# Both key-value groups' scores and values next to each other on TensorE in an attention phase

**Profile.** One profiled execution on the slowest core, in us unless ns is written; L12 is line 12 of the kernel. 1 busy time (PEld: TensorE's weight loads), 2 busy tenths in 40 slices (PEclk: granted clock), 3 DMA queues, 4 the chain that ended last, 5 costly groups with the idle time before them and its releaser, 6 DMA issues. The chain is left out here.

```text
span 3068.2 us, 36032 instructions
## 1 busy us (share of the span) xinstructions
PE 2684.5 (87%) x12550; PEld 2189.4 (71%) x12550; DVE 2081.9 (68%) x4465; ACT 706.3 (23%) x1943; POOL 1264.0 (41%) x1028
## 2 busy tenths in 40 slices
PE   4789879899999989999974976899999979999991
PEld 2644457788888868888852765788888868888881
DVE  2355347888888976666665246987888886666666
ACT  2334232124444410000003423113444420000000
POOL 0000000165556776655550000065456676566562
PEclk7879989999999999999986987999999989999996
DMA  7146013399999999999992213189999999999995
GB/s 290 63 183 269 33 43 141 110 410 358 349 366 409 403 383 409 409 409 409 409 410 97 95 42 111 63 338 382 351 352 401 409 398 398 409 409 409 409 409 222
DMA packets 242715, 917.84 MB, mean 299 GB/s; under 512 B 27088, under 2 KB 28144, under 8 KB 234992
## 3 DMA queue, kind: packets, MB, share of 16 engines
q0 software_dynamic: 147456, 536.94, 44.7%
q1 hardware_dynamic: 95088, 378.73, 32.1%
HBM read 909.27 MB, written 6.29 MB: 298 GB/s over the span
## 5 line engine op out<-in xcount | busy, mean ns | idle before, releaser
L1179 POOL DMA_INDIRECT all_xT<-in_u_rows,peer_eidx x280 | 357.9, 1278 | 1196.1 <-DVE peer_eidx L1393 993.2
L1190 PE MATMUL exp_out<-peer_hd,all_ring 128*128 128x256 f32 x2752 | 625.0, 383 | 30.4 <-SPq L1152 20.0
L1216 PE MATMUL exp_down<-peer_gates,all_ring 128*128 128x256 f32 x2720 | 613.7, 382 | 18.9 <-DMA all_ring<-in_peer_v 18.7
L1190 PEld LDWEIGHTS exp_out<-peer_hd,all_ring 128*128 128x128 f32 x2752 | 521.3, 192 | 111.2 <-SPq L1152 20.4
L1216 PEld LDWEIGHTS exp_down<-peer_gates,all_ring 128*128 128x128 f32 x2720 | 508.6, 190 | 114.2 <-DMA all_ring<-in_peer_v 48.1
L1475 DVE SCALAR_TENSOR_TENSOR peer_hs<-all_xT,peer_dots,peer_hs 128x1024 f32<-128x1024 f32 x226 | 290.4, 1285 | 146.2 <-DMA all_xT<-in_peer_v,peer_eidx 141.3
L1468 DVE CUSTOM_DVE_ANT_0 all_xT<-all_xT,peer_hs 128x1024 f32<-128x1024 f32 x280 | 340.1, 1221 | 53.2 <-DMA all_xT<-in_u_rows,peer_eidx 51.7
L1216 PE MATMUL exp_down<-peer_gates,spare_ring 128*128 128x256 f32 x1376 | 320.6, 387 | 37.8 <-DVE peer_gates L1448 27.9
L1179 POOL DMA_INDIRECT all_xT<-in_peer_v,peer_eidx x230 | 267.9, 1165 | 161.0 <-DVE peer_hs L1475 131.0
L1216 PEld LDWEIGHTS exp_down<-peer_gates,spare_ring 128*128 128x128 f32 x1376 | 260.5, 192 | 88.1 <-issue 28.6
L1190 PE MATMUL exp_out<-peer_hd,spare_ring 128*128 128x256 f32 x1344 | 305.3, 380 | 5.3 <-DMA spare_ring<-in_uT 5.2
(11 more groups left out here) (273 smaller groups left out, 3813.1 us busy)
## 6 DMA issues: line engine op xcount, KB each, us to landing
all_ring<-in_uT SPq DMA_DIRECT2D x172, 512.0 KB, 6.8
all_ring<-in_peer_v SPq DMA_DIRECT2D x170, 512.0 KB, 6.8
mix_raw<-in_ada_tiles SPq DMA_DIRECT2D x48, 1024.0 KB, 9.4
spare_ring<-in_peer_v SPq DMA_DIRECT2D x86, 512.0 KB, 6.8
spare_ring<-in_uT SPq DMA_DIRECT2D x84, 512.0 KB, 6.8
all_ring<-in_w_peer_q SPq DMA_DIRECT2D x22, 512.0 KB, 3.8
all_ring<-in_w_gs_in SPq DMA_DIRECT2D x16, 512.0 KB, 3.7
all_ring<-in_w_in SPq DMA_DIRECT2D x12, 512.0 KB, 3.8
```

The costliest lines, as they stand in the source:

```text
L1179: nc.gpsimd.indirect_dma_start(out=rows[j], out_offset=None, in_=table, in_offset=bass.IndirectOffsetOnAxis(ap=q.eidx[:, b, k:k + 1], axis ...
L1190: mm = nc.tensor.matmul(outs[:, c % 2, 0:DENSE], raw[c % R][:, k, :], hd[:, k, :], start=(k == 0), stop=(k == KD - 1))
L1216: mm = nc.tensor.matmul(dn[:, m, :], raw[at % R][:, m, :], gates[:, :, c, :], start=(c == 0 and m % 2 == 0), stop=(c == NKEYS - 1), skip_g ...
```

**Old kernel.**

- time, median of 3: 3062.24 us (3061.11 to 3067.47)
- profiled execution, its own time: 3070.08 us
- its span in the profile: 3068.2 us
- busy over the span: PE, DVE, ACT, POOL: 2684.5, 2081.9, 706.3, 1264.0 us
- first and last start of a local score matmul (L549): 167.2 and 329.1 us
- last start of a value matmul (L574): 340.7 us
- granted TensorE clock over the span: 0.937

**Computes.**

```python
def latent_window_attention(q, k, v, k_ctx, v_ctx, sink):
    ...
    s_loc = jnp.einsum("bnqhgd,bnkhd->bnhgqk", qb, kb).astype(jnp.float32) * scale
    s_loc = jnp.where(mask[None, :, None, None], s_loc, NEG_INF)
    s_ctx = jnp.einsum("bnqhgd,bchd->bnhgqc", qb, k_ctx).astype(jnp.float32) * scale
    ...
    m = jnp.maximum(jnp.maximum(s_loc.max(-1, keepdims=True), s_ctx.max(-1, keepdims=True)), sk)
    p_loc = jnp.exp(s_loc - m)
    p_ctx = jnp.exp(s_ctx - m)
    inv_den = 1.0 / (p_loc.sum(-1, keepdims=True) + p_ctx.sum(-1, keepdims=True) + jnp.exp(sk - m))
    o = (jnp.einsum("bnhgqk,bnkhd->bnqhgd", (p_loc * inv_den).astype(v.dtype), vb)
         + jnp.einsum("bnhgqc,bchd->bnqhgd", (p_ctx * inv_den).astype(v.dtype), v_ctx))
```

**Change tried.** The units go over n, then j, then g, so that two units in a row are the same head number of both groups. One call of `scores` now makes both groups' local scores in a row and then both groups' context scores; the two score buffers belong to the groups and a pair waits until both units of the pair before have left them. One call of `values` makes both groups' values of a block n, alternating between the groups; each group has one buffer of transposed probabilities where there were two for alternate sets of four. The high and low halves of the result are taken once for each n on 128 partitions, where it was twice on 64.

```diff
--- before.py
+++ after.py
@@ -509,7 +509,8 @@
                  "ohi", "olo", "dft")
         q = {x: r.sem(x) for x in names}
         block = r.block()
-        units = [(n, g, j) for n in range(NB) for g in range(KV_HEADS) for j in range(Q_PER_KV)]
+        units = [(n, g, j) for n in range(NB) for j in range(Q_PER_KV) for g in range(KV_HEADS)]
+        PER_N = KV_HEADS * Q_PER_KV
         steps = range(mods.STEPS * (mods.COUNT - mods.FIRST))
 
         def spans(n):
@@ -538,17 +539,19 @@
                 mm = nc.tensor.transpose(ps_t[:, b // 4, (b % 4) * P:(b % 4 + 1) * P], src, ident[:, :])
             mm.then_inc(q["vt"], 1)
 
-            def scores(u):
-                n, g, j = units[u]
-                if u >= 2:
-                    pe.wait_ge(q["sc"], u - 1)
-                    pe.wait_ge(q["ctx"], u - 1)
-                h = slice(g * 64, g * 64 + 64)
-                lhs = qkT[h, j, n * P:(n + 1) * P]
+            def scores(pair):
+                n, _, j = units[2 * pair]
+                if pair >= 1:
+                    pe.wait_ge(q["sc"], 2 * pair)
+                    pe.wait_ge(q["ctx"], 2 * pair)
                 first, width = spans(n)[0][0], len(spans(n)) * P
-                nc.tensor.matmul(ps_s[u % 2][:, 0, 0:width], lhs, qkT[h, 4, first * P:first * P + width],
-                                 start=True, stop=True)
-                nc.tensor.matmul(ps_s[u % 2][:, 1, 0:CTX], lhs, kcT[h, :], start=True, stop=True).then_inc(q["s"], 1)
+                heads = [slice(g * 64, g * 64 + 64) for g in range(KV_HEADS)]
+                for g, h in enumerate(heads):
+                    nc.tensor.matmul(ps_s[g][:, 0, 0:width], qkT[h, j, n * P:(n + 1) * P],
+                                     qkT[h, 4, first * P:first * P + width], start=True, stop=True)
+                for g, h in enumerate(heads):
+                    nc.tensor.matmul(ps_s[g][:, 1, 0:CTX], qkT[h, j, n * P:(n + 1) * P], kcT[h, :],
+                                     start=True, stop=True).then_inc(q["s"], 1)
 
             def turn(u):
                 n, g, j = units[u]
@@ -563,53 +566,48 @@
                                              prob[u % 2][:, b * P:(b + 1) * P], ident[:, :])
                 mm.then_inc(q["tr"], 1)
 
-            def values(u):
-                n, g, _ = units[u]
-                pe.wait_ge(q["pt"], u + 1)
-                w = u // Q_PER_KV
-                if w >= 1:
-                    pe.wait_ge(q["olo"], w)
+            def values(n):
+                pe.wait_ge(q["pt"], PER_N * (n + 1))
+                if n >= 1:
+                    pe.wait_ge(q["olo"], n)
                 blocks = [b for b, _ in spans(n)] + [NB + c for c in range(NCB)]
                 for i, b in enumerate(blocks):
-                    mm = nc.tensor.matmul(ps_o[g * 64:g * 64 + 64, :], v[:, b, g * 64:g * 64 + 64],
-                                          pT[w % 2][:, i, :, :].rearrange("p j n -> p (j n)"),
-                                          start=(i == 0), stop=(i == len(blocks) - 1))
+                    for g in range(KV_HEADS):
+                        mm = nc.tensor.matmul(ps_o[g * 64:g * 64 + 64, :], v[:, b, g * 64:g * 64 + 64],
+                                              pT[g][:, i, :, :].rearrange("p j n -> p (j n)"),
+                                              start=(i == 0), stop=(i == len(blocks) - 1))
                 mm.then_inc(q["pv"], 1)
 
             scores(0)
-            scores(1)
             for u in range(len(units)):
-                if u + 2 < len(units):
-                    scores(u + 2)
+                if u % 2 == 0 and u + 2 < len(units):
+                    scores(u // 2 + 1)
                 turn(u)
-                if u >= Q_PER_KV and u % Q_PER_KV == 0:
-
-                    values(u - 1)
+                if u >= PER_N and u % PER_N == 0:
+
+                    values(u // PER_N - 1)
                 if 1 <= u <= len(steps):
                     mods.multiply(pe, u - 1)
-            values(len(units) - 1)
+            values(NB - 1)
 
         def evacuate(act, u):
 
             n, g, j = units[u]
-            w = u // Q_PER_KV
             act.wait_ge(q["tr"], u + 1)
-            if j == 0 and w >= 2:
-                act.wait_ge(q["pv"], w - 1)
+            if j == 0 and n >= 1:
+                act.wait_ge(q["pv"], n)
             blocks = len(spans(n)) + NCB
             for b0, b1 in ((0, 4), (4, blocks)):
                 if b1 > b0:
-                    last = act.activation(pT[w % 2][:, b0:b1, j, :],
+                    last = act.activation(pT[g][:, b0:b1, j, :],
                                           ps_t[:, b0 // 4, 0:(b1 - b0) * P].rearrange("p (b n) -> p b n", n=P), ACT.Copy)
             last.then_inc(q["pt"], 1)
 
-        def high_half(act, w):
-
-            n, g, _ = units[w * Q_PER_KV]
-            act.wait_ge(q["pv"], w + 1)
-            hs = slice(g * 64, g * 64 + 64)
-            act.activation(hi[hs, 0:Q_PER_KV, n * P:(n + 1) * P],
-                           ps_o[hs, :].rearrange("p (j n) -> p j n", n=P), ACT.Copy).then_inc(q["ohi"], 1)
+        def high_half(act, n):
+
+            act.wait_ge(q["pv"], n + 1)
+            act.activation(hi[:, 0:Q_PER_KV, n * P:(n + 1) * P],
+                           ps_o[:, :].rearrange("p (j n) -> p j n", n=P), ACT.Copy).then_inc(q["ohi"], 1)
 
         @block.scalar
         def _(act):
@@ -639,12 +637,12 @@
                 exponentials(u)
                 if u >= 1:
                     evacuate(act, u - 1)
-                if u > Q_PER_KV and u % Q_PER_KV == 1:
-                    high_half(act, u // Q_PER_KV - 1)
+                if u > PER_N and u % PER_N == 1:
+                    high_half(act, u // PER_N - 1)
                 if 2 <= u <= len(steps) + 1:
                     mods.keep(act, u - 2)
             evacuate(act, len(units) - 1)
-            high_half(act, len(units) // Q_PER_KV - 1)
+            high_half(act, NB - 1)
 
         @block.vector
         def _(dve):
@@ -654,13 +652,11 @@
             dve.wait_ge(q["in"], 32)
             done = [0]
 
-            def low_half(w):
-                n, g, _ = units[w * Q_PER_KV]
-                dve.wait_ge(q["ohi"], w + 1)
-                hs = slice(g * 64, g * 64 + 64)
-                nc.vector.tensor_tensor(lo[hs, 0:Q_PER_KV, n * P:(n + 1) * P],
-                                        ps_o[hs, :].rearrange("p (j n) -> p j n", n=P),
-                                        f32(hi[hs, 0:Q_PER_KV, n * P:(n + 1) * P]), ALU.subtract).then_inc(q["olo"], 1)
+            def low_half(n):
+                dve.wait_ge(q["ohi"], n + 1)
+                nc.vector.tensor_tensor(lo[:, 0:Q_PER_KV, n * P:(n + 1) * P],
+                                        ps_o[:, :].rearrange("p (j n) -> p j n", n=P),
+                                        f32(hi[:, 0:Q_PER_KV, n * P:(n + 1) * P]), ALU.subtract).then_inc(q["olo"], 1)
 
             def front(u):
 
@@ -709,11 +705,11 @@
                 if u + 1 < len(units):
                     front(u + 1)
                 back(u)
-                if u >= Q_PER_KV and u % Q_PER_KV == 2:
-                    low_half(u // Q_PER_KV - 1)
+                if u >= PER_N and u % PER_N == 2:
+                    low_half(u // PER_N - 1)
                 if 2 <= u <= len(steps) + 1:
                     mods.take(dve, u - 2)
-            low_half(len(units) // Q_PER_KV - 1)
+            low_half(NB - 1)
 
 
 def fourier_phase(nc, t, fT, tables, hi, lo, ring):
```

**Estimate beforehand.** TensorE was taken to bound the attention, busy 171.4 of 176 us. Saving 33 us at full clock, worth about 36 at clock 0.83, less 10 us of waits, was put at net 25 us: 3037 us, range 3027 to 3053.

**Effect.** Run time went down by 1.2%.

The changed kernel takes 3025.38 us (median of 4, 3021.39 to 3032.94) where the kernel before takes 3063.97 us beside it: a ratio of 0.9876, 95% interval 0.9854 to 0.9899.

A forecast was written before the change was run, and what follows sets the result against it.

The forecast's parts named there:

- TensorE bounds the phase: In the attention, TensorE is busy 171.4 of 176 us; its saved time shortens the span until VectorE's chain takes over.
- Columns and rows overlap twofold: Attention matmuls of two groups: values on different column halves overlap nearly twofold, scores on different row halves expected the same.
- 33 us of work at full clock: Attention on TensorE: halving values (about 31 us) saves 15 us, halving scores (37 us) saves 18 us.
- With the granted clock of 0.83 the 33 us are worth about 36: Attention on TensorE: at the granted clock of 0.83, the 33 us saved at full clock count as about 36 us.
- 10 us given back by waits: Attention: score pairs wait for both buffers, second units' transposes for VectorE; some 0.6 us a pair, 10 us in all.
- the 0.6 forecast: TensorE's new pair in the attention: 6.4 us at full clock, about 7.1 through VectorE, so some 0.6 us lost a pair.
- The way to the other side: Attention: scores and values do not overlap, only coarser waits remain, 12 us more, 3074 us; chance of slower 0.05.

**Why the prediction was right and wrong.**

**The main cause of the gain is the overlap of the two groups on TensorE.** The attention went from 178.1 to 137.9 us. With everything of the change kept but the overlap taken out (group 1's scores on group 0's rows, value matmuls over all 128 columns) it took 170.8 us, so the overlap is 32.9 of the 40.2 us. Of these 32.9 us, 30.2 are work and 7.3 less time at half clock, less 4.6 us of added waits. The remaining 7.3 us came with the new order and what it brought along (coarser waits, fewer and wider evacuations): 2.5 us of work and 6.5 us less time at half clock, less 1.7 us of idle.

**TensorE bounds the phase: right.** It was busy for 171.4 of 176 us, and what left it left the end.

**Columns and rows overlap twofold: right for both.** The forecast inferred the values from matmuls on four column groups that already ran beside each other, and only assumed it for the rows. Twenty value instructions took 4.51 us where ten had taken 4.50; four score instructions took 0.75 us where two had. With both groups' scores on the same rows four took 1.39 us and the attention grew by 14.9 us. The Trainium skill says in "TensorE: Matmul & The Clock Gate", section "The mechanism", that matmuls on different parts of the array run at the same time; by that rule the scores halve like the values, and the trace agrees with the numbers above.

**33 us of work at full clock: right.** The forecast halved the values (31 us) and the scores (37 us). Measured 32.7 (143.5 to 110.8), and 33.0 between the two kernels with 64-column small matmuls. With the overlap taken out and the new order kept, 2.5 of the 32.7 had already come.

**"With the granted clock of 0.83 the 33 us are worth about 36": this step failed.** It is wrong twice. As a sum it is too small: 33 us divided by 0.83 are 40, not 36. And as a mechanism it took the clock for a constant of the phase. Half clock came in separate stretches: one at the start of the phase, and then behind the modulation steps whose eight matmuls stream only 2 columns, nine of ten such steps before and five of ten after. In both kernels every stretch after the first began 1 to 4 us behind the start of such a step. With those matmuls widened to 64 columns, and only their operand and the reads of their result changed to match, these stretches vanished, the kernel before went from 3065.5 to 3049.1 us and its attention from 178 to 158 us. The change cut the half-clock loss from 29.2 to 15.4 us, 13.8 us where the forecast had put 3. Of the 13.8, 12.1 lie in the stretches behind those steps and 1.7 in the one at the start.

**10 us given back by waits: right in kind, too large.** TensorE's idle time grew by 6.2 us. Where the second unit of a pair waited at full clock it did so for up to 0.69 us, close to the 0.6 forecast, but TensorE waited for VectorE at its transposes only 10 times, 5.7 us in all, where the kernel before did so twice, 2.2 us. Where it ran the values or ran at half clock in between, and at the last pair, VectorE was done first. The second pair of scores added one wait of 2.4 us, for both buffers; the forecast named that kind of wait but gave it no term of its own.

**The sum.** Forecast 33 + 3 - 10 = 26 us, told as 25; measured 32.7 + 13.8 - 6.2 = 40.3 us, to rounding the 40.2 of the attention and near the 38.6 of the medians. The clock term missed by 11 us and the waits by 4, both toward too small a gain.

**The way to the other side.** It was priced at 3074 us: no overlap and only the coarser waits. With no overlap anywhere the kernel took 3057.6 us, ratio 0.9965 (0.9946 to 0.9983). Even then it was a little faster: beside the waits (idle +1.7 us) there were 2.5 us less work and 6.5 us less half-clock loss. The work fits the scores, which stand four in a row and pay some 0.1 us less for each kind: with both groups on the same rows four took 1.39 us, where two pairs apart took twice 0.75.

**What stays open** is why the new order has fewer slow stretches at nearly the same TensorE work: with no overlap anywhere seven of the ten 2-column steps were followed by one where it had been nine, and the loss was 22.7 instead of 29.2 us. The kernels with 64 columns show that the stretches hang on the 2-column steps, not what decides which of these steps brings one, and only the kernel before was traced twice. The stretch at the start of the phase, 7.2 us of loss in the kernel before and 5.5 in the changed one, stayed in every kernel; its cause is not shown.

**What to carry to other kernels.**

Here matmuls that use half the rows or half the columns cost nothing extra beside a partner on the other half, when the partners were issued next to each other and wrote where neither waited for the other. Price this as the full halving, and look at the next engine's step for what it gives back. When a phase's granted clock is below 1, don't divide by its mean: cut the phase in windows of a microsecond or two, find what TensorE did just ahead of each drop, and ask whether the change moves that. In the 2-column steps weight loads filled the time (2.00 of 2.00 us), and 64 columns instead of 2 cost 0.05 us a step and kept the clock up; it is worth a try wherever a matmul streams only a few columns.

**What the runs showed of the hardware.**

- A TensorE that the profile counts as busy all the time can still fall to 1.2 GHz: in the window of a 2-column step it was busy 2.00 of 2.00 us at a clock of 1.00, and in the two windows behind it again 2.00 of 2.00 us at a clock of 0.66 and then 0.50. Eight float32 matmuls (16 instructions) of 2 columns took 1.77 us to the next start, those of 64 columns 1.82 us, and the latter left the clock at 1.00. The Trainium skill says in "TensorE: Matmul & The Clock Gate", section "Why this matters for your kernels", that gaps in which TensorE is idle bring the slow clock; here it came with no idle gap in the records ahead of it.
- Matmuls on another half of the columns can start before earlier ones have started: of ten instructions of one group and then ten of the other, the second group's first started beside the first group's seventh, and all took 16 steps of 0.43 us, 7.07 us to the next start. The same page of the Trainium skill says in "The mechanism" that matmuls start and end strictly in program order, by which the second group's first would start with the first group's last, 19 steps in all; the measured 16 decide here. With 128 columns each the 20 instructions took 8.59 us to the next start. Putting such matmuls one group after the other therefore does not switch their overlap off wholly.
